# First q chunk of each layer multiplied in f32 as it lands, with loads and rotation tables reordered, in a two-layer decoder trunk

**Profiler page.** The page is one execution under the profiler, slowest core; times in us unless marked ns, Lnnn a source line. Parts: engine busy times, 40 slices in busy tenths (PEclk is TensorE's granted clock), DMA queues, the critical chain, the costliest instruction groups (busy, mean ns, idle before and its releaser), DMA issues.

```text
span 1616.6 us, 22933 instructions
## 1 busy us (share of the span) xinstructions
PE 1482.9 (92%) x9278; PEld 823.1 (51%) x9278; DVE 551.8 (34%) x714; ACT 515.7 (32%) x608; POOL 2.3 (0%) x7
## 2 busy tenths in 40 slices
PE   5999999989999989889679999999999999898895
PEld 4678678853343333323266785887533344333331
DVE  5639755650110111011165486556401110111002
ACT  6558777430001000000074586774300001000000
POOL 0000000000000000000000000000000000000000
PEclk8999999999999999999979999999999999999998
DMA  9624642888999999999937156448699999999994
GB/s 304 219 105 165 223 143 98 321 329 338 427 428 425 429 428 428 427 427 427 406 120 260 58 205 219 145 149 323 246 425 427 427 427 428 429 427 427 427 428 187
DMA packets 88050, 512.55 MB, mean 317 GB/s; under 512 B 13136, under 2 KB 13264, under 8 KB 63104
## 3 DMA queue, kind: packets, MB, share of 16 engines
q1 hardware_dynamic: 87360, 508.88, 78.0%
q10 hardware_dynamic: 576, 2.10, 0.3%
HBM read 509.92 MB, written 1.05 MB: 316 GB/s over the span
## 4 chain that ended last, share of the span: by engine, by line
PE 66%; DMA 21%; DVE 4%; issue 4%; ACT 3%; SPq 1%; DVEq 0%; ACTq 0%
PE bank L924 27%; PE bank L623 18%; DMA ring<-in_w_e_gate 10%; PE bank L639 9%; DMA ring<-in_w_e_down 6%; DMA area<-in_w_e_gate 5%; PE bank L911 3%; PE bank L594 2%; PE bank L885 2%; PE bank L790 2%; PE bank L819 1%; DVE ring L441 1%; PE bank L721 1%; DMA ring<-in_w_in 0%; ACT ring L1003 0%
## 5 line engine op out<-in xcount | busy, mean ns | idle before, releaser
L924 PE MATMUL bank<-ring,area 128*64 128x512 f32 x1952 | 432.9, 595 | 38.4 <-DMA ring<-in_w_e_down 16.1
L623 PE MATMUL bank<-xT,ring 128*128 128x256 f16 x2688 | 305.3, 275 | 8.6 <-ACT xacc L1097 3.1
L924 PEld LDWEIGHTS bank<-ring,area 128*64 128x64 f32 x1952 | 137.4, 137 | 311.1 <-issue 253.0
L623 PEld LDWEIGHTS bank<-xT,ring 128*128 128x128 f16 x2688 | 262.3, 99 | 50.9 <-issue 5.1
L441 DVE SCALAR_TENSOR_TENSOR ring<-ring 128x4096 f16<-128x4096 f32 x48 | 212.3, 4423 | 87.6 <-ACT ring L1003 87.5
L1003 ACT ACTIVATE ring<-ring 128x4096 f16<-128x4096 f32 x48 | 173.4, 3613 | 25.3 <-PE bank L623 21.2
L1623 DVE TENSOR_TENSOR area<-bank,area 128x512 f32<-128x512 f32 x32 | 22.1, 692 | 464.2 <-PE bank L924 464.2
L924 PE MATMUL bank<-area 128*64 128x512 f32 x736 | 164.9, 595 | 15.3 <-DMA area<-in_w_e_up 5.0
L1609 DVE TENSOR_TENSOR x_nat<-x_nat,bank 128x512 f32<-128x512 f32 x64 | 41.4, 682 | 263.3 <-PE bank L911 263.3
L924 PEld LDWEIGHTS bank<-area 128*64 128x64 f32 x736 | 52.2, 137 | 118.5 <-issue 96.0
L1180 ACT ACTIVATE area<-bank 128x512 f32<-128x512 f32 x32 | 19.1, 597 | 274.2 <-PE bank L594 274.2
(11 more groups left out here) (183 smaller groups left out, 1004.8 us busy)
## 6 DMA issues: line engine op xcount, KB each, us to landing
ring<-in_w_e_down SPq DMA_DIRECT2D x42, 2048.0 KB, 32.8
ring<-in_w_e_gate SPq DMA_DIRECT2D x40, 2048.0 KB, 33.2
ring<-in_w_e_up SPq DMA_DIRECT2D x40, 2048.0 KB, 32.2
ring<-in_w_in SPq DMA_DIRECT2D x38, 2048.0 KB, 8.0
area<-in_w_e_gate SPq DMA_DIRECT2D x18, 2048.0 KB, 31.3
area<-in_w_e_up SPq DMA_DIRECT2D x14, 2048.0 KB, 24.8
area<-in_w_e_down SPq DMA_DIRECT2D x14, 2048.0 KB, 36.9
spare<-in_w_e_up SPq DMA_DIRECT2D x10, 2048.0 KB, 37.1
```

The costliest lines, as they stand in the source:

```text
L623: mm = pe.matmul(bank[:, b, half * TOK:(half + 1) * TOK], w[:, wi, k, col:col + P], rhs[:, k, xi, :], start=(k == 0 and n == 0), stop=(k = ...
L924: mm = pe.matmul(bank[n * SLOTS:(n + 1) * SLOTS, b, :], lhs(k), weights(c, kk)[:, n * 512:(n + 1) * 512], start=(k == 0), stop=(k == KT - 1))
```

**Starting point.**

| what | value |
|---|---|
| median of three runs | 1617.63 us (1617.62 to 1618.48) |
| profiled execution, its time / its span | 1618.43 us / 1616.6 us |
| TensorE matmul busy | 1482.9 us (92%) |
| VectorE / ScalarE busy | 551.8 us (34%) / 515.7 us (32%) |
| mean DMA rate | 317 GB/s |
| first x transpose on TensorE, first layer | 14.25 us |
| first q matmul, first layer / second layer | 28.74 us / 829.02 us |
| granted TensorE clock, 20 to 30 / 30 to 40 / 815 to 830 us | 0.72 / 0.76 / 0.61 |
| ScalarE's load of a function table, each | 1.28 us |
| the 24 matmuls of `a` in layer two, at a granted clock near half / the copy `aT` behind them | 5.28 us / 0.37 us |
| end of z / start of `high(1)` / end of `low(2)`, layer two | 829.09 / 826.95 / 849.16 us |

**Computes.**

```python
x = input (256 x 1024); for i in range(2):
    h = x @ w_in[i]
    q_g, k_g, v_g, r_g, a_g, q_d, k_d, v_d, gate_in = split(h)   # 512, 512, 1024, 1024, 16, 3 x 1536, 2048 columns
    log_a = log_sigmoid(a_g @ w_alpha_up[i] + b_alpha[i]) / 16
    # gla_chunked, 4 heads, chunks of 64 tokens:
    b = cumsum(log_a) inside a chunk;  q_t = q*128**-.5*exp(b);  k_t = k*exp(-b);  k_s = k*exp(b_end - b)
    o = tril(q_t k_t^T) v + q_t state;   state = exp(b_end)*state + k_s^T v
    y_gla = (rms_norm(o) * gla_norm * silu(r_g)) @ w_gla_o[i]
    y_att = dilated_attention(rotary(q_d), rotary(k_d), v_d) @ w_att_o[i]      # cos/sin of positions
    mix = (sigmoid(g_gla)*y_gla + sigmoid(g_att)*y_att) @ w_out[i]
    x = layer_norm(alpha*x + mix)
    x = layer_norm(alpha*x + moe(x))     # 16 experts, SwiGLU, top-1 group of 4, top-2 inside it
```

**Patch.** Chunk 0 is no longer split: TensorE multiplies it in f32 with an f32 copy of the transposed x (`x_f32`), in two halves of four k tiles. The order on TensorE is now x transposes, q, a, k0, z0, z1, k1, v. ScalarE and VectorE each copy half of the transposed x from PSUM, and one instruction each then makes the f16 parts of x. The first loads are the identity, x in two halves, chunk 0 in two halves, the small parameters, chunk 1, and the tables. The steps that make the cosine and sine tables stand behind the k results on VectorE and behind the r results on ScalarE. The two layers are written out in place of a hardware loop. The places of `high(1)` behind `aT` on ScalarE, and of `low(2)` behind the decay copy on VectorE, are as before.

```diff
@@ -174,8 +174,7 @@
             BEFORE[_name] = _turn[_i - len(_banks)]
 
 PE_PLAN = Plan([(name, 0 if name in LAST_JOB else 1) for name in
-    [f"xT{t}{c}" for t in range(TT) for c in range(2)] + ["a", "z0", "z1"]
-    + [f"{n}{j}" for n in "qk" for j in range(2)] + [f"v{c}{t}" for c in range(2) for t in range(TT)]
+    [f"xT{t}{c}" for t in range(TT) for c in range(2)] + ["q0", "q1", "a", "k0", "z0", "z1", "k1"] + [f"v{c}{t}" for c in range(2) for t in range(TT)]
...
@@ -467,39 +468,56 @@
+            sp.dma_start(cst[:, 0:P], constants[:, 0:P]).then_inc(ident_landed, 16)
+            for t in range(TT):
+                sp.dma_start(x_nat[:, t, :], x[0, t * P:(t + 1) * P, :]).then_inc(x_landed[t], 16)
+
+            def tables(step):
+
+                if step == 0:
+                    for dst, src in small_params(0):
+                        sp.dma_start(dst, src).then_inc(small_landed, 16)
+                elif step == 1:
+                    sp.dma_start(cst[:, P:CONST_W], constants[:, P:CONST_W]).then_inc(tables_landed, 16)
+                elif step == 2:
+                    sp.dma_start(cos[:, :].bitcast(I32), positions[0:1, :].partition_broadcast(P)
+                                 .rearrange("a o e -> a (o e)")).then_inc(tables_landed, 16)
+                    sp.dma_start(w_r[:, :, 0:E], w_router.rearrange("(k p) e -> p k e", p=P)).then_inc(tables_landed, 16)
+                    sp.dma_start(b_r[:, :], b_router.rearrange("(o e) -> o e", o=1).partition_broadcast(P)
+                                 .rearrange("a o e -> a (o e)")).then_inc(tables_landed, 16)
+
+            for layer in range(DEPTH):
+                before = layer * FRONT_CHUNKS
                 passes = sp.snap(passes_reg)
                 for c, (w, col, width) in enumerate(front):
 
                     if c < STAGES:
                         sp.wait_ge(weights_used, place_left(passes, f"r{c}"))
                         apart(sp)
-                    sp.wait_ge(split_done, before + (c + 1))
-                    src = w[:, bass.ds(layer, 1), :, col:col + width].rearrange("p o k c -> p (o k) c")
-                    sp.dma_start(staged(c, width), src).then_inc(landed[c % STAGES], 16)
+                    elif c == STAGES:
+                        sp.wait_ge(chunk_done, before + (1 + STAGES))
+                    else:
+                        sp.wait_ge(split_done, layer * SPLIT + (c - STAGES))
+                    src = w[:, layer:layer + 1, :, col:col + width].rearrange("p o k c -> p (o k) c")
+                    if c == 0:
+                        sp.dma_start(staged(c)[:, 0:4, :], src[:, 0:4, :]).then_inc(first_rows, 16)
+                        sp.dma_start(staged(c)[:, 4:8, :], src[:, 4:8, :]).then_inc(landed[0], 16)
+                    else:
+                        sp.dma_start(staged(c, width), src).then_inc(landed[c % STAGES], 16)
+                    if layer == 0:
+                        tables(c)
...
@@ -642,12 +647,13 @@
 
                 def x_transposed():
                     for t in range(TT):
-                        pe.wait_ge(x_ready, layer * TT + (t + 1))
+                        if layer == 0:
+                            pe.wait_ge(x_landed[t], 16)
+                        else:
+                            pe.wait_ge(x_ready, (layer - 1) * TT + (t + 1))
                         for c in range(2):
                             ended(f"xT{t}{c}", transposes(4 * c + t, [x_nat[:, t, k * P:(k + 1) * P]
                                                                       for k in range(4 * c, 4 * c + 4)]))
-
-                    pe.wait_ge(dve_done, D("xT11"))
...
                     pe.wait_ge(dve_done, D(f"ln1n{t}{c}"))
@@ -666,24 +672,48 @@
 
                 x_transposed()
 
-                pe.wait_ge(dve_done, D("wa"))
+                def first_chunk():
+
+                    for half in range(2):
+                        if half == 0:
+                            pe.wait_ge(act_done, A("xT10"))
+                            pe.wait_ge(dve_done, D("xT11"))
+                            pe.wait_ge(first_rows, (layer + 1) * 16)
+                        else:
+                            pe.wait_ge(landed[0], layer * (FRONT_CHUNKS // STAGES * 16) + 16)
+                        for j in range(2):
+                            for i in range(2):
+                                m = (2 * j + i) * P
+                                for k in range(4 * half, 4 * half + 4):
+                                    mm = pe.matmul(bank[:, 4 + j, i * TOK:(i + 1) * TOK], staged(0)[:, k, m:m + P],
+                                                   x_f32[:, k, :], start=(k == 0 and i == 0),
+                                                   stop=(k == KT - 1 and i == 1))
+                            if half == 1:
+                                ended(f"q{j}", mm)
+
+                def decay_inputs(j):
+
+                    for i in range(2):
+                        h = 2 * j + i
+                        mm = pe.matmul(bank[:, j, i * TOK:(i + 1) * TOK], w_au[:, h * DK:(h + 1) * DK], aT,
+                                       start=True, stop=True)
+                    ended(f"z{j}", mm)
+
+                first_chunk()
+                pe.wait_ge(act_done, A("x_hi"))
+                pe.wait_ge(dve_done, D("x_lo"))
                 for k in range(KT):
                     for n, (wi, xi) in enumerate(PRODUCTS):
                         mm = pe.matmul(bank[0:RANK, 2, 0:TOK], w_a16[:, wi, k, :], xT[:, k, xi, :],
                                        start=(k == 0 and n == 0), stop=(k == KT - 1 and n == 2))
                 ended("a", mm)
+                arrived(1)
+                ended("k0", two_tiles(6, parts(1), 0, xT))
+                pe.wait_ge(small_landed, (layer + 1) * SMALL)
                 pe.wait_ge(act_done, A("aT"))
-                for j in range(2):
-                    for i in range(2):
-                        h = 2 * j + i
-                        mm = pe.matmul(bank[:, j, i * TOK:(i + 1) * TOK], w_au[:, h * DK:(h + 1) * DK], aT,
-                                       start=True, stop=True)
-                    ended(f"z{j}", mm)
-
-                for c in range(2):
-                    arrived(c)
-                    for j in range(2):
-                        ended(f"{'qk'[c]}{j}", two_tiles(4 + 2 * c + j, parts(c), j, xT))
+                decay_inputs(0)
+                decay_inputs(1)
+                ended("k1", two_tiles(7, parts(1), 1, xT))
...
@@ -1005,15 +1039,12 @@
                 def quads(b):
                     return bank[:, b, :].rearrange("p (k t) -> p k t", k=4)
 
-                def x_high(step):
-                    for t in range(TT):
-                        for c in range(2):
-                            act.wait_ge(*Pn(f"{step}{t}{c}"))
-                            act.activation(xT[:, 4 * c:4 * c + 4, 0, t * P:(t + 1) * P], quads(4 * c + t), ACT.Copy,
-                                           scale=X_SCALE).then_inc(act_done, 1)
-
-                x_high("xT")
-                high(0)
+                for t in range(TT):
+                    act.wait_ge(*Pn(f"xT{t}0"))
+                    act.activation(x_f32[:, 0:4, t * P:(t + 1) * P], quads(t), ACT.Copy).then_inc(act_done, 1)
+                act.wait_ge(act_done, A("xT10"))
+                act.wait_ge(dve_done, D("xT11"))
+                act.activation(xT[:, :, 0, :], x_f32, ACT.Copy, scale=X_SCALE).then_inc(act_done, 1)
                 act.wait_ge(*Pn("a"))
                 act.activation(aT, bank[0:RANK, 2, 0:TOK], ACT.Copy, scale=UNSCALE).then_inc(act_done, 1)
                 high(1)
...
@@ -1049,6 +1082,8 @@
                         .then_inc(act_done, 1)
                     if j == 1:
                         high(7)
+                if layer == 0:
+                    rope_tables()
                 for t in range(TT):
...
@@ -1248,22 +1280,19 @@
                     V.scalar_tensor_tensor(out=lo, in0=src, scalar=scale, in1=hi, op0=ALU.mult, op1=ALU.subtract)\
                         .then_inc(dve_done, 1)
 
-                def x_low(step):
-                    for t in range(TT):
-                        for c in range(2):
-                            dve.wait_ge(act_done, A(f"{step}{t}{c}"))
-                            xv = xT[:, 4 * c:4 * c + 4, :, t * P:(t + 1) * P]
-                            low_part((xv[:, :, 0, :], xv[:, :, 1, :]), quads(4 * c + t), X_SCALE)
-
-
-                dve.wait_ge(small_ready, layer + 1)
+                for t in range(TT):
+                    dve.wait_ge(*Pn(f"xT{t}1"))
+                    V.tensor_copy(x_f32[:, 4:8, t * P:(t + 1) * P], quads(4 + t)).then_inc(dve_done, 1)
+                dve.wait_ge(small_landed, (layer + 1) * SMALL)
                 V.tensor_scalar(w_a16[:, 0, :, :], w_a[:, :, :], W_SCALE, None, ALU.mult).then_inc(dve_done, 1)
                 own("wa", 1)
                 low_part((w_a16[:, 0, :, :], w_a16[:, 1, :, :]), w_a[:, :, :], W_SCALE)
```

(86 more changed lines are left out.)

**After the run.** Change in run time: +2.3%.

The changed kernel takes 1655.87 us in the median (1654.59 to 1656.7) beside 1618.06 us for the kernel before on the same chip: ratio 1.0234, 95% interval 1.0217 to 1.025, so 37.8 us slower. The profiled execution has a span of 1654.8 us, 38.2 us more than before.

What follows compares the result with a forecast made beforehand. The prediction took a dependence chain through all three engines at each layer's front as the bound, with TensorE gapless behind it. Terms 22 + 12 + 4 + 3 - 1 gave 40 us more: 1657 us, 8 in 10 between 1640 and 1673.

Steps and rivals of the forecast that it cites:

- A shift of v passes to the end: Behind each layer's front: TensorE is busy without gaps, so any shift of v's start reaches the kernel's end.
- The chain of layer two: Layer two's front, q through low(2): low(2) ends and v starts near 873, 22 us later than 851.7.
- The f32 rate: q on TensorE: 64 f32 instructions of 256 columns take 14.3 us, about 16.5 with the clock partly low.
- Layer one: Layer one's front: q starts near 9 instead of 28.7, but v at about 65 instead of 52.8, 12 us later.
- The low clock: TensorE idle before k0 and v: its clock drops, costing some 2 us a layer, 4 in the sum.
- The rotation steps: Behind r on ScalarE: two table loads and three activations cost up to 3 us.
- Written-out layers: Both layers written out instead of looped: gives back perhaps 1 us.
- The way to the other side: Fronts: a, high(1), low(1) under f32 q, z before k0's wait; v 13 and 3 us earlier, 1604 us.
- The sum: Whole kernel: 22 + 12 + 4 + 3 - 1 = 40 us slower, giving 1657 us.

**Why the prediction was right.**

**Main cause.** The new TensorE order q, a (the gate columns), k0 (the first half of k), z (the rank-16 product of a), k1 strings steps in a row that used to overlap, because the high part of chunk 1 is still made behind `aT` and the low part of chunk 2, which v needs, still behind the decay copy. Put alone into the kernel before, that order cost 57.9 us (1675.71 beside 1617.85). With a and z moved between the halves of q, and all else of the change kept, the kernel took 1614.74 us instead of 1655.87. With z alone put ahead of k0 it took 1628.58 us, and with the high part of chunk 1 alone put ahead of `aT` 1637.04 us. No run moved the low part of chunk 2, so its share is read from the chain and not measured apart.

**A shift of v passes to the end: right, but not for the reason given.** The forecast had TensorE busy without gaps behind v. It has gaps in both kernels. These are their windows over layer one's expert stage, up to the last x transpose of layer two, the kernel before and then the changed one (stretch, length, busy time of TensorE, its weight loads, VectorE, ScalarE and GpSimd, granted clock, DMA share, GB/s):

```profile
346.40:817.15 470.75, 425.78 (x2135) 170.93 (x2133) 68.97 (x133) 46.93 (x73) 0.95 (x1) 0.99 0.98 410
360.70:831.28 470.58, 427.13 (x2136) 171.48 (x2134) 69.72 (x134) 45.07 (x71) 0.95 (x1) 0.99 0.98 410
```

TensorE is idle for 45.0 us in the first and 43.5 in the second, for the larger part waiting for expert weights and for the norm ahead of the transposes. The gaps took up nothing because the loads moved too: the first expert load is issued at 295.85 us instead of 281.90, 14.0 us later, and v of layer one ends 13.9 us later (87.34 for 73.49). Of the 38.2 us between the spans, 34.2 stand before v (11.7 and 22.5) and 3.7 in and behind v of the two layers.

**The chain of layer two, forecast 22 us: measured 22.5.** Forecast were q and a to 837.4, k0 from 846 (28.8 us behind the last transpose), z, and 18.6 us to the end of the low part of chunk 2 near 873. That is 21.3 us behind 851.7; the 22 needs k0 at the upper end of its range, 8 us. Measured: k0 28.2 us behind the last transpose, 7.5 us long, z ready 9.5 us after k0's start, the low part of chunk 2 done 19.3 us after that. In these 19.3 us lies a table load of 1.28 us that the forecast did not have.

**The f32 rate: right.** Forecast 14.3 us for 64 instructions of 256 columns, 16.5 with some low clock; measured 16.15 and 16.21. In layer two the granted clock was 0.50 up to 836 us and 1.00 from 838. In layer one the record grants 1.00 through all of q, yet TensorE got through 7 instructions from 12 to 14 us and 11 in each 2 us later; what held the first ones is not shown. In the kernel with z ahead of k0, layer one had 11 from 12 to 14 us and its q took 14.05 us, 439 ns a matmul; an f16 matmul of the same shape takes 109 ns (10.49 us for 96). The Trainium skill, "FP8 and Floating Point Precision", section "TensorE Precision Notes", says that true FP32 makes four passes through the array; the ratio here, 4.0, agrees. Since an f32 matmul stands for three f16 ones, f32 q is a third longer, while chunk 0 leaves ScalarE (3.6 us) and VectorE (4.4 us).

**Layer one, forecast 12 us: measured 11.7.** Early loads did let q start 19 us earlier (9.63 for 28.74), and the longer chain took more than that back: v starts at 64.50 instead of 52.77.

**The low clock, forecast 4 us: measured about 3.5.** In the gap before v the granted clock was 0.50 from 55 to 64 us in layer one and 0.62 from 875 to 885 us in layer two, and v then takes 22.8 us in layer one for 20.7, and 22.3 in layer two for 20.9. k0 took 7.5 us behind its gap and 5.34 with the high part of chunk 1 made early, where it has none; the forecast had counted this in k0.

**The rotation steps, forecast up to 3 us on the path: measured nearly nothing.** The forecast held against them two table loads and three activations on ScalarE. This term failed. I took the two function-table loads along with the steps, as the kernel before has at its start (0.81 and 13.88 us). In the new place they need none: timeline of the changed kernel, ScalarE:

```profile
108.34 0.60 ACT L1081 ACTIVATE area<-bank 128x512 f32<-128x512 f32 x1 [4.64 <-PE bank L628]
108.84 0.50 ACT L1020 ACTIVATE sin<-xacc,cst 128x256 f32<-128x256 f32 x1
109.23 0.41 ACT L1021 ACTIVATE xacc<-xacc 128x256 f32<-128x256 f32 x1
109.67 0.51 ACT L1023 ACTIVATE cos<-xacc,cst 128x256 f32<-128x256 f32 x1
110.09 1.06 ACT L1089 ACTIVATE area<-bank 128x512 f32<-128x512 f32 x2
```

The steps stand right behind the last Silu and right ahead of the copies, and the table in place served all of them. They hold ScalarE for 1.25 us, mostly while TensorE is busy. From r's start to the raw projections it is 39.35 us (87.34 to 126.69) for 39.23 before.

**Written-out layers, forecast 1 us back: no saving seen.** This term failed too. In layer two the changed kernel loads a table at 870.88, between the softplus steps and so on the chain, for 1.28 us; the kernel before loaded one at 811.92, ahead of the x copies and under the transposes, and none between those steps. The Trainium skill, "ScalarE activation tables: per-element evaluation and per-set limits", section "Table sets in the compiler and the runtime", says that the compiler's back end places the loads per block. The load did move here, and it stands at the same place in all four kernels with written-out layers and at the x copies in both with the loop; whether the missing loop is why was not tried apart. Its 1.28 us lie inside the 22.5.

**The way to the other side.** The forecast gave 1604 us for a kernel in which the chain to v runs under q and k, with v 13 us earlier in layer one and 3 in layer two. With a and z between the halves of q the kernel took 1614.74 us: v came 8.1 us earlier in layer one and, counted from the last transpose, 2.3 us later in layer two. The chain from z to the low part of chunk 2 ended behind k by 0.9 us in layer one and 2.1 in layer two. At the head of that chain the first half of q took 9.2 and 9.4 us, beside 7.0 for half of a q of 14.05 us; in layer two the granted clock was 0.50 from 811.8 to 816 us.

**The sum.** It hit within 1.1 us (1657 for 1655.87), in part by luck: the failed rotation term, 3 us too much, met a saving of 1 us that did not come and a table load of 1.28 us that was not foreseen.

**What to carry to other kernels.**

When an instruction is moved ahead on the busiest engine, list what every other engine still does behind the results that have now moved back: here ScalarE made chunk 1's high part behind `aT`, VectorE made chunk 2's low part behind the decay, and with these two places kept, a local reordering cost 57.9 us. Put the small matmuls that head a long chain through the other engines (here a and z, under 5 us) ahead of the large ones that can hide it. An early start is worth only what the next join lets through: q started 19 us earlier and v 12 us later.

**What the runs showed of the hardware.**

TensorE's clock fell in the middle of its work, without a long gap. In the kernel with a and z inside q, TensorE ran 24 matmuls of `a` with 16 output rows (2.8 us), was idle for 0.55 us, ran eight instructions of z on 16 rows (2.0 us) and went on with f32 q. Its windows over that stretch (stretch, length, busy (x instructions), granted clock, DMA share, GB/s):

```profile
18.00:20.00 2.00, 2.00 (x14) 1.00 1.09 413
24.40:26.00 1.60, 1.60 (x5) 0.51 1.05 387
26.00:28.00 2.00, 2.00 (x7) 0.54 0.94 225
28.00:30.00 2.00, 2.00 (x11) 1.00 0.04 7
```

The clock was at its upper level (2.4 GHz) before `a` and at the lower one (1.2 GHz) from 24.4 us to near 28, in full f32 work behind z. The same came in layer two (1.00 from 818 to 821, 0.58 and 0.50 from 826.3 to 830, 1.00 from 830). The second half of q took 8.85 and 8.86 us for the 7.0 that is half of an f32 q of 14.05 us, so each time it held up q by about 1.8 us. For v this cost nothing here: v waited for the low part of chunk 2, which came 0.9 and 2.1 us after k's end.
